# Moving the second expert pair's gate product into the first pair's turn, in a two-layer transformer kernel

### Which function is being tuned?

```python
x = _layernorm(DEEPNORM_ALPHA * x + h, ln_g[layer, 0], ln_b[layer, 0])
f = _grouped_moe(x, router_w, router_b, moe_w_gate[layer], moe_w_up[layer], moe_w_down[layer])
x = _layernorm(DEEPNORM_ALPHA * x + f, ln_g[layer, 1], ln_b[layer, 1])
...
for e in range(N_EXPERTS):
    h = jax.nn.silu(t @ w_gate[e]) * (t @ w_up[e])
    y = y + combine[:, e:e + 1] * (h @ w_down[e])
```

### What was edited?

Pair 1's gate product is moved from pair 1's turn to pair 0's, behind pair 0's up product and ahead of its transpose, and writes bank 3, not bank 6. `rows(0)` now stands behind the transpose and `rows(1)` behind pair 0's down product. Both `scale_rows` run in pair 1's turn, around its transpose, and VectorE's two halves of the scaled residual follow pair 1's hidden product. Both halves of the first combine run in pair 2's turn, around its transpose. The loads are not touched.

```diff
-GB_BANKS = ((2, 3), (1, 3))
+GB_BANKS = ((2, 1), (0, 3))
+SECOND_GATE_BANK = 3
...
-        hT = [scratch[:, a:a + 256].rearrange("p (k c) -> p k c", k=FF // P) for a in (768, 512)]
+        hT = [scratch[:, a:a + 256].rearrange("p (k c) -> p k c", k=FF // P) for a in (512, 768)]
...
                 def scale_rows(half):
 
                     pe.wait_ge(*gb_loaded(l, 1))
+                    if half:
+                        pe.wait_ge(*m("s_ready", 2))
...
                     if n == 0:
                         for t in range(TT):
-                            pe.wait_ge(*scaled((x_first, x_second)[t], l, c))
+                            pe.wait_ge(*scaled((x_first, x_second)[t], l, 1))
...
-                        else:
+                        elif i > 1:
                             last = gate_or_up(0, s, buf)
...
                         if first:
+                            pe.wait_ge(*m("xg_ready", 2))
+                            pe.wait_ge(*rings[l][1]("gate", gate_loads(1, 1)))
+                            gate_or_up(0, 1, 0, bank=SECOND_GATE_BANK).then_inc(m["gate_ps"], 1)
+                            transpose()
                             rows(0)
-                            transpose()
-                            rows(1)
...
-                    if 1 <= i <= FIRST_SPLIT:
+                    if i == 1:
+                        pe.wait_ge(*m("row_sb_a", TT))
+                        pe.wait_ge(*m("row_sb_d", TT))
+                        scale_rows(0)
+                        transpose()
+                        scale_rows(1)
+                    elif i == 2:
+                        combine(0, 0)
+                        transpose()
+                        combine(0, 1)
+                    elif 2 < i <= FIRST_SPLIT:
                         combine((i - 1) // 2, 1 - i % 2)
                         transpose()
-                        if i == 1:
-                            scale_rows(1)
...
                         if first:
-                            scale_rows(0)
+                            rows(1)
...
-                silu(1)
+                silu(1, bank=SECOND_GATE_BANK)
...
                     hidden(i)
+                    if i == 1:
+                        scale_shift_half(l, 0)
+                        scale_shift_half(l, 1)
...
                 weights(1)
-                scale_shift_half(l, 0)
                 for i in range(1, PAIRS, 2):
                     odd_pair(i)
-                    if i == 1:
-                        scale_shift_half(l, 1)
```

More of the change, by code:

```diff
@@ L1118, in rows, with gate_or_up @@
                       .then_inc(m["row_ps"], 1)
-                def gate_or_up(u, s, buf, ks=range(KD)):
+                def gate_or_up(u, s, buf, ks=range(KD), bank=6):
                     for k in ks:
                         for j in range(2):
-                            last = mm(psum[j * WIN:(j + 1) * WIN, 6, u * FF:(u + 1) * FF],
+                            last = mm(psum[j * WIN:(j + 1) * WIN, bank, u * FF:(u + 1) * FF],
                                       xg[:, buf, k, j * WIN:(j + 1) * WIN], slot_gu(s, j)[:, u, k, :],
@@ L1195, in pair @@
                         pe.wait_ge(*m("xg_ready", i * 2))
-                    pe.wait_ge(*rings[l][s]("gate", gate_loads(i, s)))
+                    if i != 1:
+                        pe.wait_ge(*rings[l][s]("gate", gate_loads(i, s)))
                     if not first:
@@ L1648, in upper, with silu @@
                     act.copy(half(c), psum[:, 4 + c, :]).then_inc(m["y_act"], 1)
-                def silu(i, first=False):
+                def silu(i, first=False, bank=6):
                     act.wait_ge(*m("gu_ps", i + 1))
@@ L1653, in silu @@
                         act.wait_ge(*m("ht_ps", i))
-                    act.activation(act_s, psum[:, 6, 0:FF], ACT.Silu).then_inc(m["s_ready"], 1)
+                    act.activation(act_s, psum[:, bank, 0:FF], ACT.Silu).then_inc(m["s_ready"], 1)
                 def transposed(i, b, opening=False):
```

### What does the profiler show before the change?

How to read it: one execution, slowest core, us unless ns; L and a number is a source line. 1 busy time by engine, 2 the same in 40 slices (tenths; PEclk the granted TensorE clock), 3 DMA queues, 4 the chain that set the end, 5 groups by cost and what they waited for, 6 DMA issues and landing times.

```text
span 692.5 us, 9915 instructions
## 1 busy us (share of the span) xinstructions
PE 648.4 (94%) x3756; PEld 383.5 (55%) x3756; DVE 304.2 (44%) x654; ACT 195.3 (28%) x400; POOL 130.9 (19%) x151
## 2 busy tenths in 40 slices
PE   9999999999999999898988997999999999988994
PEld 6969878664533333334556966866453333333552
DVE  4667745747232232231266565574723223222225
ACT  4658661531011100100156245353101110010112
POOL 0504110050010101000059690005001010110001
PEclk9999999999999999999999999999999999999997
DMA  9990039889999999999997019378999999999993
GB/s 327 367 390 5 1 146 423 345 323 400 423 422 421 420 421 422 422 420 420 399 417 321 1 66 423 127 291 332 396 423 421 420 422 420 422 421 423 420 398 136
DMA packets 44495, 235.72 MB, mean 340 GB/s; under 512 B 3912, under 2 KB 6136, under 8 KB 21408
## 3 DMA queue, kind: packets, MB, share of 16 engines
q1 hardware_dynamic: 44016, 234.37, 83.6%
q0 software_dynamic: 432, 0.70, 0.3%
HBM read 234.00 MB, written 1.05 MB: 339 GB/s over the span
## 4 chain that ended last, share of the span: by engine, by line
PE 64%; DMA 19%; SPq 9%; DVE 4%; ACT 3%; issue 1%; DVEq 0%; ACTq 0%
PE psum L643 61%; DMA ring<-in_moe_w_up 12%; DMA ring<-in_mla_w_kv_b 4%; DMA ring<-in_diff_w_qkv 3%; SPq L508 3%; SPq L576 2%; SPq L570 2%; PE psum L1139 1%; SPq L493 1%; PE psum L979 1%; PE psum L1031 1%; ACT ring_rounded L1501 1%; SPq L495 1%; ACT scratch L1403 0%; ACT scratch L1660 0%
## 5 line engine op out<-in xcount | busy, mean ns | idle before, releaser
L643 PE MATMUL psum<-ring,work 128*64 128x256 f32 (+2 forms) x1488 | 233.8, 467 | 13.4 <-DMA ring<-in_moe_w_up 12.0
L643 PEld LDWEIGHTS psum<-ring,work 128*64 128x64 f32 (+1 forms) x1488 | 112.3, 139 | 135.9 <-issue 103.8
L643 PE MATMUL psum<-ring,scratch 128*64 128x512 f32 (+1 forms) x528 | 120.1, 585 | 3.8 <-ACT scratch L1660 3.8
L2359 DVE SCALAR_TENSOR_TENSOR scratch<-psum,small,scratch 128x256 f32<-128x256 f32 x30 | 14.5, 484 | 209.1 <-ACT scratch L1654 209.1
L2467 POOL COPY work<-work 128x512 f32 x60 | 37.1, 620 | 300.2 <-PE psum L643 296.1
L1654 ACT ACTIVATE scratch<-psum 128x256 f32<-128x256 f32 x32 | 12.3, 383 | 270.2 <-PE psum L643 270.2
L643 PEld LDWEIGHTS psum<-ring,scratch 128*64 128x64 f32 x528 | 35.6, 136 | 68.0 <-issue 56.7
L643 PE MATMUL psum<-ring_rounded 128*128 128x256 f32 (+2 forms) x230 | 66.3, 308 | 0.0
L643 PE MATMUL psum<-ring_rounded,x_T_rounded 128*128 128x512 f32 x192 | 60.9, 398 | 0.0
L643 PE MATMUL psum<-x_T_rounded,ring_rounded 128*128 128x256 f32 x256 | 44.8, 285 | 0.3 <-ACT ring_rounded L1368 0.3
L643 PEld LDWEIGHTS psum<-ring_rounded 128*128 128x128 f32 x230 | 41.9, 191 | 2.0
(11 more groups left out here) (291 smaller groups left out, 820.5 us busy)
## 6 DMA issues: line engine op xcount, KB each, us to landing
ring<-in_moe_w_gate SPq DMA_DIRECT2D x60, 1024.0 KB, 15.3
ring<-in_moe_w_up SPq DMA_DIRECT2D x60, 1024.0 KB, 17.5
ring<-in_moe_w_down SPq DMA_DIRECT2D x60, 1024.0 KB, 16.9
ring<-in_diff_w_qkv SPq DMA_DIRECT2D x5, 2048.0 KB, 20.7
ring<-in_diff_w_o SPq DMA_DIRECT2D x1, 4096.0 KB, 19.1
ring<-in_mla_w_o SPq DMA_DIRECT2D x1, 4096.0 KB, 33.2
ring<-in_moe_w_gate SPq DMA_DIRECT2D x4, 768.0 KB, 7.9
ring<-in_moe_w_up SPq DMA_DIRECT2D x4, 768.0 KB, 26.3
```

The lines of the kernel that those rows point to most:

```text
L643: return pe.matmul(dst, lhsT, rhs, start=start, stop=stop, skip_group_check=True)
L2359: dve.scalar_tensor_tensor(out=h_sb, in0=up, scalar=gate_col, in1=act_s, op0=ALU.mult, op1=ALU.mult).then_inc(m["h_ready"], 1)
```

### How long did it take before?

| what | before |
|---|---|
| median of 3 runs | 693.67 us (692.39 to 695.95) |
| the profiled execution | 694.63 us, span 692.5 us |
| TensorE matmul busy | 648.4 us (94%) |
| VectorE, ScalarE, GpSimd busy | 304.2, 195.3, 130.9 us |
| HBM read | 234.00 MB, 339 GB/s over the span |
| chain that ended last | PE 64%, DMA 19%, SyncE's queue 9% |

### What was predicted before the run?

The prediction took weight transfers, not TensorE, to bound both expert stages. Pair 3's down issue 2.8 us later, less 0.7 to 1 us back, netted about +1.8 us a layer, +3.6 in two: 697.2 us, range 694.3 to 700.2.

### What happened to the run time?

Slower: a run takes 0.74% more time than it did.

| kernel | median | ratio to before, 95% interval |
|---|---|---|
| before | 693.92 us (692.28 to 696.3) | 1 |
| changed | 699.67 us (697.61 to 701.51) | 1.0074 (1.0056 to 1.0092) |

The account below looks back on a forecast made before the run.

Parts of the forecast that it names:

- The first hole: In each layer's opening, pair 3's down transfers wait for pair 0's later down product: issued 2.8 us later, into an empty queue.
- the dip to 336 and 356 GB/s: Low transfer rates in the opening before the change; forecast to go, giving back 0.7 us, perhaps 1.
- Pair 4's up weights: Transfers in each layer's opening, forecast to be issued about 1.2 us earlier, as part of what comes back.
- Net 1.8 us a layer: Forecast loss per layer: pair 3's down transfers 2.8 us later, less 0.7 us, perhaps 1, coming back.
- TensorE idles near 2 us there, but the queue is full by then.: At pair 1's hidden product, later because key rows and gates follow pair 0's down: near 2 us idle, with the queue full.
- The forecast of +3.6 us: Total forecast slowdown over two layers, from about +1.8 us a layer.
- the other outcome that the forecast named: Earlier gate product gives back about 1 us a layer, ending near 691.7 us; no separate chance given.
- the starved stretch: Opening of each layer, where the transfer queue starves; the other outcome had gate and up issues set it, not the down issue.

### Why was the prediction right in direction and range, and short by a third?

**The main cause.** Both expert stages end at the pace of the weight transfers (in both kernels the chain that ended last runs through a 26.02 us transfer just before the last pairs, 4.1 us later after the change), so what the transfer queue loses in a layer's opening is paid at the end: the changed kernel loses 5.1 us more of transfer time in the two openings and takes 5.1 us longer (1.0074, 1.0056 to 1.0092, of before). The moved gate product opens two holes in the queue. It stands ahead of pair 0's down product and so delays the issue of pair 3's down transfers by 3.0 us; and since the second row product, the gates and the hidden rows of pair 1 now come behind that down product, it delays pair 1's down product and with it the issue of pair 4's down transfers, by 5.1 and 3.4 us in the two layers. With the gate product put back alone the kernel took 1.0013 (0.9998 to 1.0029) of before.

**The first hole, behind pair 3's down transfers: right.** The forecast was that pair 3's down transfers would be issued 2.8 us later, into an empty queue, and that 0.7 to 1 us a layer would come back because pair 4's gate weights stand right behind. The issue came 3.0 us later (16.09 us after the first gate product started, against 13.07), the queue fell to 14 GB/s, and the dip to 336 and 356 GB/s that followed before vanished. Pair 4's up weights, forecast 1.2 us earlier, came only 0.4 us earlier. Net 1.8 us a layer were forecast; with zero products filling TensorE's wait for pair 1's hidden rows, which leaves this hole and takes the other away, the kernel was 2.1 us above before (1.0030, 1.0016 to 1.0045) and lost 2.8 us more of transfer time, so 1 to 1.4 us a layer. This term was sized somewhat too large.

**The step that failed: "TensorE idles near 2 us there, but the queue is full by then."** This is the wait for pair 1's hidden rows. The idle time was right, 2.08 us in both layers, and the queue was full in it (434 and 418 GB/s in layer 0). But the wait was treated as costless, and it was not: in layer 0 TensorE's granted clock fell from 1.00 to 0.50, the lower level of 1.2 GHz, after two one-row products and that wait. Pair 1's down product then took 6.17 and 5.15 us in the two layers, not 3.65, and pair 4's down transfers were issued so late that the queue ran dry again some 10 us after the wait (172 GB/s in a 2 us window of layer 0; in layer 1 the lowest was 365). With nine products of zeros, 2.12 us, in the place of the wait the clock stayed at 1.00 in both layers and 3.1 us of the 5.1 us came back, though the hidden rows came no earlier. So what was left out is the halved clock on top of the wait: 3.1 us by the timed runs, give or take 1.6, and 2.3 us by lost transfer. The forecast of +3.6 us against 5.1 measured hides one term too large and one left out; that the two errors partly cancel, and that 699.67 us still falls inside a range that ended at 700.2, is luck.

The Trainium skill, "TensorE: Matmul & The Clock Gate", Part 1, states that the default state is throttled and that activity releases the throttle. The traces agree with that in kind: 0.50 after the one-row products and the wait, 1.00 with the zeros in it; the last section has falls without a wait.

**Why the two holes do not add.** The late issues act in a row on one queue that issues in a fixed order: pair 4's gate transfers went out at 162.07, right behind the late down transfers, and at 156.05 where they were put ahead of them. Filling only the first hole, by that change of order, gave 0.8 us (1.0062, 1.0042 to 1.0083): in layer 0 the queue ran dry some 14 us later instead, at 111 and 180 GB/s. Bringing only the hidden rows forward, by the second row product ahead of pair 0's down product, gave 1.2 us (1.0056, 1.0038 to 1.0074); neither gain is clear of noise. Both together gave all of it (1.0001, 0.9985 to 1.0017). This is also why the other outcome that the forecast named, 691.7 us if the gate and up issues set the starved stretch, did not come: in the changed kernel these transfers stand behind the delayed down transfers, and further on the next down issue sets the pace.

### What carries over to other kernels?

Where a transfer queue bounds the kernel, price a reordering of the compute by when each buffer comes free in the order in which the queue issues its loads, and go on to the next late issue after the first: here a hole that was filled at one came back at the other. Work moved ahead is not free if what it delays is the release of a buffer. And price a new wait on TensorE twice, once as a wait and once as the halved clock that the work behind it may get; a few products of zeros in the wait told the two apart here.

### What was not expected of the hardware?

The clock fell also where the trace shows TensorE busy and nearly without a wait. With the second row product ahead of pair 0's down product, TensorE went in layer 0 from the up product through four one-row products and two transposes (165.20 to 167.8 us) straight into the down product, and the clock was at 0.50 soon after; the product took 5.35 us in both layers. With the gate product put back, the same order of work kept 3.65 us in layer 0 and took 5.35 us in layer 1, and so it did with pair 4's gate transfers ahead and the second row product early. In the kernel before, one half of the one-row products stood in another place, and the clock stayed at 1.00 in both openings. Why the clock falls behind the same order in one layer and not in the other is open; no run here settles it.
